# A 64-row tile for one of the two score matmuls in an encoder's attention

## The edit

The second score matmul reads 64 partitions of both operands instead of 128: those in which the high part of the query lies. The result is (q_hi + q_lo) x k_hi + q_hi x k_lo; the product of the two remainders is left out. Nothing is moved; since one line is added, the lines behind it have numbers higher by one afterwards.

```diff
@@ -1321,6 +1321,7 @@
                         if g % 8 == 0:
 
                             pe.wait_ge(qkt_done.sem, qkt_done.at(layer, TT * (1 + k) + 2 * seq + 2))
+                        rows = slice(HD * (h % 2), HD * (h % 2) + HD)
                         a, b = q_stack(k, h)
                         keys = slice(seq * SEQ, (seq + 1) * SEQ)
                         for qt in range(2):
@@ -1328,7 +1329,7 @@
                             out = ps[:, SC + g % 2, qt * 256:(qt + 1) * 256]
                             pe.matmul(out, stat[:, a, b, t * P:(t + 1) * P], k_split[:, k_block(k, h // 4, 0), keys],
                                       start=True, stop=False, skip_group_check=True)
-                            ins = pe.matmul(out, stat[:, a, b, t * P:(t + 1) * P], k_split[:, k_block(k, h // 4, 1), keys],
+                            ins = pe.matmul(out, stat[rows, a, b, t * P:(t + 1) * P], k_split[rows, k_block(k, h // 4, 1), keys],
                                             start=False, stop=(k == 0), skip_group_check=True)
```

## The program it belongs to

```python
def global_axial_attention(q, k, v, q_gain, k_gain, ang2d):      # 8 heads of 64, 2 key heads
    q = apply_rope(rms_norm(q, q_gain, QK_EPS), ang2d) * (HEAD_DIM ** -0.5)
    k = apply_rope(rms_norm(k, k_gain, QK_EPS), ang2d)
    ...
        s = jnp.einsum('bqkgd,bskd->bkgqs', qblk, k)
        p = jax.nn.softmax(s, axis=-1)
        return jnp.einsum('bkgqs,bskd->bqkgd', p, v)

def window_sink_attention(q, k, v, sink, ang1d):                  # 8 heads of 64, band of 128, a sink
    ...
        s = jnp.einsum('bqkgd,bskd->bkgqs', qblk, kblk)
        s = jnp.where(mask, s, -jnp.inf)
        m = jnp.maximum(jnp.max(s, -1, keepdims=True), sink_l)
        e = jnp.exp(s - m)
        denom = jnp.sum(e, -1, keepdims=True) + jnp.exp(sink_l - m)
        return jnp.einsum('bkgqs,bskd->bqkgd', e / denom, vblk)

def encoder_trunk(x, p, ...):
    for i in range(DEPTH):                                        # DEPTH = 2
        mix = hybrid_mixer(x, w_in[i], ...)                       # both attentions, then w_out
        x = layer_norm(ALPHA * x + mix, ln1_g[i], ln1_b[i])
        ffn = conv_glu(x, w_up[i], conv_w[i], conv_b[i], w_down[i])
        gate = jax.nn.sigmoid(x @ w_ple_gate[i] + b_ple_gate[i])
        x = layer_norm(ALPHA * x + ffn + gate * (p[i] @ w_ple[i]), ln2_g[i], ln2_b[i])
```

## Baseline

| | us |
|---|---|
| median of 3 runs | 1259.58 (1259.45 to 1260.09) |
| the profiled execution's own time | 1259.45 |
| its span, first to last instruction | 1257.6 |
| PE busy | 1223.7 (97%), 6152 matmuls |
| PEld busy | 1026.3 (82%) |
| DVE busy | 570.7 (45%) |
| POOL busy | 539.1 (43%) |
| ACT busy | 486.8 (39%) |
| mean granted clock of PE | 0.996 |

### One profiled run, no edit

One profiled execution on the slowest core, in us unless ns is written; L12 is line 12 of the kernel. 1 busy time (PEld: TensorE's weight loads), 2 busy tenths in 40 slices (PEclk: granted clock), 3 DMA queues, 4 the chain that ended last, 5 costly groups with the idle time before them and its releaser, 6 DMA issues.

```text
span 1257.6 us, 17927 instructions
## 1 busy us (share of the span) xinstructions
PE 1223.7 (97%) x6152; PEld 1026.3 (82%) x6152; DVE 570.7 (45%) x864; ACT 486.8 (39%) x855; POOL 539.1 (43%) x276
## 2 busy tenths in 40 slices
PE   7999999999999999999999999999999999999996
PEld 6778888888888888888878888888888888888885
DVE  7887765842122224211498676575322122431117
ACT  3446553325433433233143665532443343332321
POOL 6532315446444444344274312334654444434433
PEclk9999999999999999999999999999999999999998
DMA  6321204234323332223132202314443333323331
GB/s 213 101 68 51 68 25 144 84 101 134 116 84 100 100 101 91 78 100 100 54 103 69 78 23 69 90 62 129 124 121 102 94 100 101 101 67 101 100 101 67
DMA packets 121317, 116.72 MB, mean 93 GB/s; under 512 B 4769, under 2 KB 95905, under 8 KB 121249
## 3 DMA queue, kind: packets, MB, share of 16 engines
q1 hardware_dynamic: 121248, 115.85, 29.9%
HBM read 113.74 MB, written 2.10 MB: 92 GB/s over the span
## 4 chain that ended last, share of the span: by engine, by line
issue 41%; POOL 27%; PE 22%; DVE 6%; DVEq 2%; POOLq 1%; DMA 1%; ACT 0%; SPq 0%; ACTq 0%
POOL w_lo L502 25%; PE ps L1189 4%; PE ps L1191 4%; PE ps L1190 4%; PE ps L1360 4%; PE ps L1346 2%; PE ps L1329 1%; POOL ln_r L508 1%; DVE hbuf L911 1%; PE ps L1331 1%; DVE stat L941 1%; PE ps L1371 1%; DMA x<-in_x_prompt_dram 1%; POOLq L501 1%; DVE row_max L949 1%
## 5 line engine op out<-in xcount | busy, mean ns | idle before, releaser
L502 POOL TENSOR_TENSOR w_lo<-raw,w_hi 128x1024 fp32r<-128x1024 f32 x192 | 467.2, 2437 | 540.2 <-ACT w_hi L590 540.2
L1189 PE MATMUL ps<-xt_hi,w_hi 128*128 128x512 f32 x704 | 273.9, 389 | 0.0
L1190 PE MATMUL ps<-xt_lo,w_hi 128*128 128x512 f32 x704 | 273.9, 389 | 0.0
L1191 PE MATMUL ps<-xt_hi,w_lo 128*128 128x512 f32 x704 | 273.9, 389 | 0.0
L590 ACT ACTIVATE w_hi<-raw 128x1024 fp32r<-128x1024 f32 x192 | 201.6, 1054 | 124.6 <-PE ps L1191 66.3
L1189 PE MATMUL ps<-w_hi,stat 128*128 128x512 f32 x480 | 190.0, 396 | 0.0
L1191 PE MATMUL ps<-w_hi,stat 128*128 128x512 f32 x480 | 187.2, 390 | 0.0
L1190 PE MATMUL ps<-w_lo,stat 128*128 128x512 f32 x480 | 187.1, 390 | 0.0
L1190 PEld LDWEIGHTS ps<-xt_lo,w_hi 128*128 128x128 f32 x704 | 132.2, 188 | 27.5
L1189 PEld LDWEIGHTS ps<-xt_hi,w_hi 128*128 128x128 f32 x704 | 132.2, 188 | 27.4
L1191 PEld LDWEIGHTS ps<-xt_hi,w_lo 128*128 128x128 f32 x704 | 132.2, 188 | 27.3
(11 more groups left out here) (120 smaller groups left out, 1392.7 us busy)
## 6 DMA issues: line engine op xcount, KB each, us to landing
raw<-in_w_up_dram SPq DMA_DIRECT2D x88, 512.0 KB, 3.8
raw<-in_w_down_dram SPq DMA_DIRECT2D x44, 512.0 KB, 3.3
raw<-in_w_in_dram SPq DMA_DIRECT2D x26, 512.0 KB, 3.7
raw<-in_w_out_dram SPq DMA_DIRECT2D x16, 512.0 KB, 3.8
raw<-in_w_ple_gate_dram SPq DMA_DIRECT2D x16, 512.0 KB, 3.9
scratch<-in_ln_g_dram SPq DMA_DIRECT2D x5, 512.0 KB, 4.6
scratch<-in_ln_b_dram SPq DMA_DIRECT2D x5, 512.0 KB, 6.2
raw<-in_w_ple_dram SPq DMA_DIRECT2D x4, 512.0 KB, 3.7
```

Source lines behind the costliest of these rows:

```text
L502: pool.tensor_tensor(w_lo[:, n, :], raw[:, n % RAW, :], w_hi[:, n, :].bitcast(F32), ALU.subtract).then_inc(w_split.sem, 1)
L1189: pe.matmul(out, a[0], b[0], start=first, stop=False)
L1190: pe.matmul(out, a[0], b[1], start=False, stop=False)
L1191: return pe.matmul(out, a[1], b[0], start=False, stop=last)
```

## Expected

PE's own instruction pace was taken to bound the two attention stretches. From 1259.45 us, 256 boundaries at 0.11 us added 28.2 and absorbed waits took off 2, giving 1285.7, forecast as 1286 us, range 1258.5 to 1330.

## Timing with the edit

The edit cost 3.1% of the run time.

The changed kernel takes 1298.2 us (median of 4 runs, 1296.7 to 1301.9) against 1259.6: a ratio of 1.031, with a 95% interval of 1.029 to 1.033. It is 38.6 us slower. The forecast was 1286, with a range of 1258.5 to 1330.

The account below looks back on a forecast made before the run.

Parts of the forecast that it names:

- What bounds the kernel: In the two attention stretches, PE's own instruction pace sets the time, 3.20 us a step, with few short waits.
- Where the cost arises: At tile-height boundaries ahead of and behind the edited score matmul, the next weight load may lose its cover.
- The count of 256 boundaries: Edited line runs 128 times, with one tile-height boundary ahead and one behind: four a step, 256 in the run.
- The price of a boundary, taken as 0.11 us: At each tile-height change, one uncovered weight load costs 0.11 us; 256 of them make 28.2 us.
- rival (b): At each boundary the array empties before the load: 0.27 us each, 69 us less some 3, 1325.6 us; chance 0.28.
- the forecast's step of 3.64 us: An attention step of 3.20 us grows by 4 x 0.11 = 0.44 us to 3.64 us.
- The sign given for the edited line: In the changed profile, the edited score matmul still shows 128 instructions with records of about 280 ns each.
- All boundaries at one price: Every boundary around the edited line, in both kinds of head, is charged the same 0.11 us.
- What is taken up, put at 2 us: PE's waits in the two stretches, 9.3 us in 13 pieces, each shrink by under 0.44 us, absorbing 2 us.
- The clock, given no share: In both stretches the clock stays at its upper level, 1.00, so it adds no time.
- no price at a boundary: At the tile changes PE keeps loading ahead, spacing stays 0.12 us and time 1259.5 us; chance 0.27.
- the gain: At the edited line a 64-row load or matmul is quicker, saving 1.3 us, 1258.1 us; over 0.2%: chance 0.03.

Follow-up runs that it names:

- both64: Changed kernel's order, but both score matmuls, not only the second, on the same 64 rows: 1284.1 us (ratio 1.019).
- group64: Changed kernel with a step's score matmuls ordered first, first, second, second, mask products last, and one start mark per bank; second ones on 64 rows: 1274.1 us (1.011).
- one64: Changed kernel, but only the second query tile's second score matmul on 64 rows: 1275.8 us (ratio 1.013).
- ffhh64: Changed kernel with score matmuls ordered first, first, second, second, mask products last; second ones on 64 rows, start mark on each query tile: 1274.5 us (1.011).
- ffhh128: Kernel before with score matmuls ordered first, first, second, second, mask products last; all on 128 rows, start mark on each query tile: 1258.2 us (0.998).

## Looking back

### Why the prediction held, and which of its steps did not

**What bounds the kernel.** Right. PE's own pace set the two stretches, and what was added to it came out at the end: outside of them the time moved by 0.2 us.

**Where the cost arises.** Right: at the boundary on both sides of the edited line, a load uncovered each time, no saving from fewer rows. The count of 256 boundaries is right, and both64, group64 and one64 follow the boundaries and not the 64-row matmuls.

**The price of a boundary, taken as 0.11 us.** This is the step that failed. The uncovered load was sized right, but the term ahead of it was put at nothing: for another 0.10 us nothing new enters, and into a float32r matmul the boundary costs 0.19 to 0.20. That is the mechanism of my rival (b), "the array emptied first", which I had priced at 0.27 from the modelled end of a matmul's record, 0.28 us after its start. That end is 0.07 to 0.08 later than the moment at which the next load begins. The Trainium skill, page TensorEngine Tiling (Array Packing), Key Properties, has a change of tiling mode drain TensorE. The traces agree with that as far as they go: they show the 0.10 us, and not the emptying itself. In size the truth lay between forecast and rival, and the forecast's step of 3.64 us came out at 4.00. The sign given for the edited line, a record of about 280 ns, failed with it: the record is 380.

**All boundaries at one price.** Also wrong. The 64 that lead into a bf16 mask product cost 0.09. By steps it is 32 x 0.80 for the first kind and 32 x 0.57 (0.19 + 0.09 + 0.19 + 0.09 + 0.01) for the second, 44 us in place of 28.2, or 0.17 us a boundary on average.

**What is taken up, put at 2 us.** It was more. From 22 us a stretch by the chain, 18.8 arrived in the second one: 3 us a stretch, some 6 in all, of which the waits account for 5.1 (10.4 us before, 5.3 after). The earlier trace rows begins the second stretch at 695 us and so missed 1.1 us of these waits. I had let each piece shrink by less than one step's growth, but two waits of 1.0 and 1.1 us went entirely, more than the 0.80 us by which a step grew. That a wait for something begun several steps earlier shrinks by the growth of all of them would explain it; no run separates this.

**The clock, given no share.** Wrong in some executions: 0 to 5 us. Twice 18.8 is 37.6 us, and 1259.6 + 37.6 = 1297.2 is what executions without the fall take. The median of 1298.2 has some of it in it.

The errors of the main terms, 16 us too little price and about 4 too little cover, partly cancelled. That the time still fell 12 us from the forecast, in a range of 1258.5 to 1330, is therefore partly luck: half of what a boundary costs was not in the sum. The rival "no price at a boundary" and the gain are both out.

### What to carry to other kernels

In this PE-bound stretch, fewer rows saved nothing. What counted is how often the tile height changes from one matmul to the next, here 0.19 us each time where a 32-bit weight load comes behind it, more than a whole matmul of 256 columns (0.12). If a 64-row matmul is wanted, group all of them; where a bf16 product stands in the sequence anyway, let it be the instruction behind the last (0.09 us instead of 0.19). And read the weight-load lane as well as the matmul lane: in these traces a load that starts together with its own matmul, not with the one before, was time on the path.

### What the runs showed of the hardware that was not expected

- A change of tile height costs the same into 64 rows, out of 64 rows, and with 32 rows: 0.31 us on the chain for a 256-column float32r matmul instead of 0.12. With a bf16 load behind it 0.16 instead of 0.07.
- Matmuls of 64 rows on the same half of the array run at the full pace among themselves (0.12 us).
- Standing a float32r matmul behind a bf16 mask product of 128 columns costs 0.05 us (0.17 instead of 0.12). Putting the two mask products together took 1.7 us off the kernel before.
- A start mark on a matmul into one part of a PSUM bank makes the next matmul into another part of that bank overwrite (ffhh64, ffhh128); with one mark for the bank both parts add. The Trainium skill, page PSUM — Partial Sum Buffer, The four PSUM rules, has a start clear, for the whole bank, the bits that record what has been written, so that the next matmul there overwrites; the runs agree.
- The clock fell to 1.2 GHz for 10.2 us behind a stretch in which PE reads 9.30 of 10.2 us busy, with no wait longer than 0.90 us.
